# Stores of the casting passes on SyncE's queue, output rows normalised one block behind, and another order at the start

**Profile.** One profiled execution on the slowest core, in us unless ns is written; L12 is line 12 of the kernel. 1 busy time (PEld: TensorE's weight loads), 2 busy tenths in 40 slices (PEclk: granted clock), 3 DMA queues, 4 the chain that ended last, 5 costly groups with the idle time before them and its releaser, 6 DMA issues.

```text
span 4387.3 us, 72796 instructions; the slowest of 8 cores (4359.4 to 4387.3 us)
## 1 busy us (share of the span) xinstructions
PE 4230.1 (96%) x25332; PEld 1966.7 (45%) x25332; DVE 2064.5 (47%) x3247; ACT 1578.7 (36%) x2568; POOL 251.9 (6%) x633
## 2 busy tenths in 40 slices
PE   4988999999999999999999999999999999999997
PEld 2444444444444444444444444444444444444443
DVE  2464534554345543465444653446434554345533
ACT  3235223363332532336242352325333362223622
POOL 1100002000010000100001000000001000010000
PEclk8999999999999999999999999999999999999998
DMA  8785668886555412552245422453225521345212
GB/s 177 172 197 133 150 144 210 187 174 152 127 187 150 128 65 82 172 150 96 77 159 150 141 77 77 142 150 115 77 106 185 145 105 68 130 143 156 71 71 85
DMA packets 188003, 579.60 MB, mean 132 GB/s; under 512 B 32928, under 2 KB 99200, under 8 KB 144128
## 3 DMA queue, kind: packets, MB, share of 16 engines
q1 hardware_dynamic: 157872, 446.63, 33.2%
q0 software_dynamic: 28544, 123.87, 13.3%
q10 hardware_dynamic: 1232, 4.46, 0.3%
HBM read 518.37 MB, written 128.05 MB: 147 GB/s over the span
## 4 chain that ended last, share of the span: by engine, by line
PE 88%; DMA 4%; DVE 3%; issue 2%; ACT 2%; SPq 0%; DVEq 0%; POOL 0%; ACTq 0%; POOLq 0%
PE ps L593 58%; PE ps L566 15%; PE ps L930 5%; PE ps L743 5%; PE ps L1112 3%; DMA tmp_t<-xp 1%; DVE tmp_t L256 1%; DMA tmp_t<-x 1%; DMA gls<-tmp_t 1%; ACT tmp_t L250 1%; DVE tmp_t L253 1%; PE ps L998 1%; PE ps L763 1%; PE ps L764 1%; DMA wring<-wblk 1%
## 5 line engine op out<-in xcount | busy, mean ns | idle before, releaser
L593 PE MATMUL ps<-hT,wring 128*128 128x512 bf16 x9216 | 2092.9, 380 | 22.7 <-DVE co L260 6.0
L593 PEld LDWEIGHTS ps<-hT,wring 128*128 128x128 bf16 x9216 | 890.5, 98 | 1104.6 <-issue 74.8
L253 DVE TENSOR_TENSOR tmp_t<-ps,tmp_t 128x512 f32<-128x512 f32 (+1 forms) x720 | 456.8, 638 | 1309.6 <-PE ps L593 1180.8
L250 ACT ACTIVATE tmp_t<-ps 128x512 f32<-128x512 f32 (+2 forms) x948 | 542.0, 587 | 978.7 <-PE ps L593 655.4
L566 PE MATMUL ps<-hT,wring 128*128 128x512 bf16 x3072 | 699.4, 382 | 16.5 <-ACT tmp_t L250 13.6
L250 ACT ACTIVATE tmp_t<-ps,pc 128x512 f32<-128x512 f32 (+1 forms) x432 | 277.3, 646 | 972.1 <-PE ps L593 914.7
L566 PEld LDWEIGHTS ps<-hT,wring 128*128 128x128 bf16 x3072 | 294.4, 98 | 350.2 <-issue 34.6
L250 ACT ACTIVATE tmp_t<-co 128x512 bf16<-128x512 f32 x256 | 157.2, 627 | 441.3 <-DVE co L260 429.6
L253 DVE TENSOR_TENSOR tmp_t<-tmp_t 128x512 f32<-128x512 f32 (+2 forms) x292 | 188.3, 645 | 184.2 <-ACT tmp_t L250 168.0
L743 PE MATMUL ps<-wring 128*32 128x512 bf16 (+1 forms) x4608 | 241.2, 362 | 17.5 <-DVE tT L253 5.1
L250 ACT ACT_TABLE_LOAD x155 | 198.9, 1283 | 147.6 <-PE ps L593 32.4
(11 more groups left out here) (107 smaller groups left out, 2528.8 us busy)
## 6 DMA issues: line engine op xcount, KB each, us to landing
wring<-wbf SPq DMA_DIRECT2D x204, 1024.0 KB, 5.9
wring<-wblk POOLq DMA_DIRECT2D x68, 1024.0 KB, 13.9
wbf<-wring SPq DMA_DIRECT2D x68, 1024.0 KB, 14.3
wring<-glp SPq DMA_DIRECT2D x288, 135.0 KB, 4.0
wring<-cwd SPq DMA_DIRECT2D x128, 256.0 KB, 5.0
tmp_t<-xp SPq DMA_DIRECT2D x56, 512.0 KB, 6.0
glp<-tmp_t POOLq DMA_DIRECT2D x128, 128.0 KB, 2.9
x<-tmp_t POOLq DMA_DIRECT2D x32, 512.0 KB, 6.4
```

The lines of the kernel that those rows point to most:

```text
L250: S.op("act", lambda e: e.activation(out=out, in_=in_, func=func, **kw), reads=reads, writes=writes)
L253: S.op(eng, lambda e: e.tensor_tensor(out=out, in0=in0, in1=in1, op=op), reads=reads, writes=writes)
L593: ins = e.matmul(outs[i], lhsT=wk(sl[i], kk, jj * 128), rhs=rr[i][:, kk, 0:NT], start=(kk == 0), stop=(kk == 7))
```

**Old kernel.**

- time, median of 3 runs: 4384.3 us (4381.9 to 4389.05)
- the profiled execution: its own time: 4388.95 us
- its span on the slowest core (6): 4387.3 us
- spans of the eight cores: 4359.4 to 4387.3 us
- TensorE busy: 4230.1 us (96%)
- VectorE / ScalarE / GpSimd busy: 47% / 36% / 6%
- chain that ended last: share of TensorE: 88%
- span 0-40, 40-80, 80-120 us: TensorE busy: 13.4, 19.3, 31.4 us
- span 40-80, 80-120, 120-160 us: granted clock: 0.74, 0.81, 0.90
- span 360-440 us: TensorE busy, granted clock: 65.9 us of 80, 0.91
- span 4340-4390 us: TensorE busy: 18.8 us

**Reference program.**

```python
def mixer_layer(x, ...):                                  # D_MODEL 1024, bf16 products on the chip
    h = rmsnorm(x, norm_g)
    (a_b, a_c, a_x, a_z, b_in, b_z, c_u, c_v, c_z, g_a, g_b, g_c) = split(h @ w_in)   # 13 x 1024 columns
    y_a = a_b * causal_dwconv(prev_a, a_c * a_x, conv_a_w) * silu(a_z)                # 3 taps
    glu = b_in[..., :W_B] * sigmoid(b_in[..., W_B:])
    y_b = silu(layernorm(causal_dwconv(prev_b, glu, conv_b_w) + conv_b_b)) * silu(b_z)  # 31 taps
    v = layernorm(gelu(c_v))                              # an output of the sample group
    y_c = gelu(c_u) * chunk_spatial_mix(v, w_s, b_s) * silu(c_z)
    m = sum(sigmoid(g_k + gate_b[k]) * (y_k @ w_branch[k]))
    return x + m @ w_out, ...                             # and the last rows of the convolutions' inputs
y_prompt = rmsnorm(x after both layers, final_g)          # (16, 2048, 1024); y_sample (8, 64, 1024)
```

**Patch.** The stores of the passes over the first pair (GLU outputs, x after layer 0, v of the sample, the outputs of layer 1) go to SyncE's queue; those of the other passes stay on GpSimd's. In `Out`, the reciprocal, the scaling and the release of a row block's buffers come one block later, after the next block's addition and sum of squares. At the start five row blocks are loaded first instead of eight, the first weight load waits for the second row block instead of the third, the first four blocks are normalised together with ScalarE and VectorE taking turns, and in the first GLU stage the four gate projections of the first weight block come before the first value projection. The two LayerNorm rows for the sample's v are loaded at the start of the v stage, into buffers of their own.

```diff
@@ -401,6 +401,7 @@
                 P.tile = {"t0": tiles[2 * pr], "t1": tiles[2 * pr + 1], "s": None}
                 P.groups = [[TL[0], SS], [TL[1]]] if pr == 0 else [[TL[0]], [TL[1]]]
                 P.pend = {}
+                P.sq = "sp" if pr == 0 else "pool"
                 passes.append(P)
         for pi, P in enumerate(passes):
             P.nxt = passes[pi + 1] if pi + 1 < len(passes) else None
@@ -606,10 +607,14 @@
             return oa, ob
 
 
-        def row_rstd(r, xr, res, junk, jres):
+        def row_sq(xr, res, junk, jres):
             g = st_new()
-            ACT(junk, xr, AF.Square, res, jres + (("st", g, 0),), scale=1.0 / 32.0, accum_out=ST(g, 0)[0:r, :])
+            r = junk.shape[0]
+            ACT(junk, xr, AF.Square, res, tuple(jres) + (("st", g, 0),), scale=1.0 / 32.0, accum_out=ST(g, 0)[0:r, :])
             ACT(ST(g, 1)[0:r, :], ST(g, 0)[0:r, :], AF.Sqrt, (("st", g, 0), "epsc"), (("st", g, 1),), bias=epsc[0:r, 0:1])
+            return g
+
+        def row_rec(g, r):
             RECIP(ST(g, 2)[0:r, :], ST(g, 1)[0:r, :], (("st", g, 1),), (("st", g, 2),))
             return ST(g, 2)[0:r, :], ("st", g, 2)
 
@@ -634,7 +639,10 @@
             tps = []
             for i, (seg, s, xr, res) in enumerate(rows):
                 xv, xres = xn_buf(seg, s)
-                ACT(xv, xr, AF.Copy, res + (("st", g, 2),), xres, scale=ST(g, 8 + i)[0:R_, :])
+                if both and i % 2:
+                    TS(xv, xr, ST(g, 8 + i)[0:R_, :], ALU.mult, res + (("st", g, 2),), xres)
+                else:
+                    ACT(xv, xr, AF.Copy, res + (("st", g, 2),), xres, scale=ST(g, 8 + i)[0:R_, :])
                 tps.append(lambda seg=seg, s=s: transpose(N, seg, s))
             return tps
 
@@ -665,36 +673,54 @@
             return i
 
 
+        def glu_gate(grp, pg, t1):
+            for seg in grp:
+                ACT(tv(seg, t1), pg[seg.k][0], AF.Sigmoid, pg[seg.k][1], (TR(seg, t1),))
+
+        def glu_value(P, T, j, pa, t1):
+            l = P.l
+            t2 = tm.one()
+            for seg in P.groups[T]:
+                NT = seg.NT
+                aa, ra = pa[seg.k]
+                gl = tb(seg, t2)[:, 0:NT]
+                TT(gl, aa, tv(seg, t1), ALU.mult, ra + (TR(seg, t1),), (TR(seg, t2),))
+                if not seg.smp:
+                    q, ti = P.tile[seg.k]
+                    last = ti == TPS - 1
+                    dst = glp.ap()[l, q, j][:, KB - 1 + ti * TS_:KB - 1 + ti * TS_ + TS_]
+                    DMA(dst, gl, (TR(seg, t2),), (("glp", l, q, ti, j),), "gl%d" % (j % 4), eng=P.sq)
+                else:
+                    last = True
+                    DMA(gls.ap()[l, j][:, KB - 1:KB - 1 + SAMP], gl, (TR(seg, t2),), (("gls", l, j),),
+                        "gs%d" % (j % 2), eng=P.sq)
+                if last:
+                    TT(seg.gfin[:, j, :], aa[:, NT - (KB - 1):NT], tv(seg, t1)[:, NT - (KB - 1):NT], ALU.mult,
+                       ra + (TR(seg, t1),), (R(seg, "gfin"),))
+            tm.give(t1, t2)
+            glu_done.add((P.i, T, j))
+
         def stage_glu(P):
             l = P.l
             du = 0
             for T, grp in enumerate(P.groups):
+                gates = {}
                 for j in range(NCH):
                     h, jj = j // 4, j % 4
...
+                    if P.i == 0 and j == 0 and T == 0:
+                        for i in range(4):
+                            bb = proj(P, grp, ("bg", 0), i)
+                            gates[i] = tm.one()
+                            glu_gate(grp, {seg.k: (bank_ap(bb[seg.k], seg.NT), PSR(bb[seg.k])) for seg in grp}, gates[i])
+                    if j in gates:
+                        bb = proj(P, grp, ("ba", h), jj)
+                        pa = {seg.k: (bank_ap(bb[seg.k], seg.NT), PSR(bb[seg.k])) for seg in grp}
+                        t1 = gates[j]
+                    else:
+                        pg, pa = proj2(P, grp, ("bg", h), ("ba", h), jj)
+                        t1 = tm.one()
+                        glu_gate(grp, pg, t1)
+                    glu_value(P, T, j, pa, t1)
                     if T == 1 and jj == 3:
                         wfree(P, ("bg", h))
                         wfree(P, ("ba", h))
@@ -915,6 +941,13 @@
         def stage_cv(P):
             l = P.l
             s0, s1 = wslot(P, ("cv", 0)), wslot(P, ("cv", 1))
+            bc = []
+            if SS in P.groups[0]:
+                for src in (ln_c_g, ln_c_b):
+                    i2 = tm.pair()
+                    a2, r2 = prow(i2)
+                    DMA(a2[0:SAMP, :], src[l].partition_broadcast(SAMP), (), r2, plane())
+                    bc.append(i2)
             for grp in P.groups:
                 for seg in grp:
                     r = seg.rows
@@ -957,13 +990,11 @@
                             res + (("st", g, 2), ("st", g, 5)), ores)
                         if seg.smp:
                             COPY(seg.v(s)[0:r, :], ga, res, seg.vres(s))
-                            for src, op in ((ln_c_g, ALU.mult), (ln_c_b, ALU.add)):
-                                i2 = tm.pair()
+                            for i2, op in zip(bc, (ALU.mult, ALU.add)):
                                 a2, r2 = prow(i2)
-                                DMA(a2[0:r, :], src[l].partition_broadcast(r), (), r2, plane())
                                 TT(ga, ga, a2[0:r, :], op, res + r2, res)
                                 tm.give(i2, i2 + 1)
-                            DMA(nvs[l], ga, res, (), "nv", eng="pool")
+                            DMA(nvs[l], ga, res, (), "nv", eng=P.sq)
                         tm.give(i, i + 1)
             wfree(P, ("cv", 0))
             wfree(P, ("cv", 1))
@@ -1099,7 +1130,8 @@
             def run(self):
                 P, l, N = self.P, self.P.l, self.P.nxt
                 so = [wslot(P, ("o", 0)), wslot(P, ("o", 1))]
-                late = []
+                self.late = []
+                second = None
                 for n, (seg, s) in enumerate(self.rows):
                     r = seg.rows
                     self.fetch()
@@ -1123,25 +1155,39 @@
                     TT(xr, xr, ps[0:r, b2 * 512:b2 * 512 + D], ALU.add, res + PSR(b2, b2 + 1), res)
                     if l == 0:
                         r0 = row0(seg, P, s)
-                        DMA(x1[r0:r0 + r, :], xr, res, (("x1", r0),), "xw%d" % (n % 4), eng="pool")
-                        late.append((n, prep_rows(N, [(seg, s, xr, res)])[0]))
+                        DMA(x1[r0:r0 + r, :], xr, res, (("x1", r0),), "xw%d" % (n % 4), eng=P.sq)
+                        g = row_sq(xr, res, *xn_buf(seg, s))
                     else:
                         xi = tm.one()
-                        rs, rr = row_rstd(r, xr, res, tmp_t[0:r, xi * TW:xi * TW + 512].bitcast(BF16), TRB(xi))
+                        g = row_sq(xr, res, tmp_t[0:r, xi * TW:xi * TW + 512].bitcast(BF16), TRB(xi))
                         tm.give(xi)
-                        ga, gres = prow(self.gf)
-                        STT(xr, xr, rs, ga[0:r, :], ALU.mult, ALU.mult, res + gres + (rr,), res)
-                        DMA(ydst(seg, P, s), xr, res, (), "y%d" % (n % 4), eng="pool")
-                        if self.tps:
-                            self.tps.pop(0)()
-                    tm.give(i, i + 1)
-                    while late and late[0][0] <= n - 2:
-                        late.pop(0)[1]()
+                    if second is not None:
+                        second()
+                    second = lambda n=n, seg=seg, s=s, i=i, xr=xr, res=res, g=g: self.row_end(n, seg, s, i, xr, res, g)
+                    if self.tps:
+                        self.tps.pop(0)()
+                    while self.late and self.late[0][0] <= n - 2:
+                        self.late.pop(0)[1]()
+                second()
                 if self.gf is not None:
                     tm.give(self.gf, self.gf + 1)
                 assert not self.tps
                 if N is not None:
-                    N.pend = {2 * i + 1: [t] for i, (_, t) in enumerate(late)}
+                    N.pend = {i: [t] for i, (_, t) in enumerate(self.late)}
+
+            def row_end(self, n, seg, s, i, xr, res, g):
+
+                P, N = self.P, self.P.nxt
+                rs, rr = row_rec(g, seg.rows)
+                if P.l == 0:
+                    xv, xres = xn_buf(seg, s)
+                    ACT(xv, xr, AF.Copy, res + (rr,), xres, scale=rs)
+                    self.late.append((n, lambda: transpose(N, seg, s)))
+                else:
+                    ga, gres = prow(self.gf)
+                    STT(xr, xr, rs, ga[0:seg.rows, :], ALU.mult, ALU.mult, res + gres + (rr,), res)
+                    DMA(ydst(seg, P, s), xr, res, (), "y%d" % (n % 4), eng=P.sq)
+                tm.give(i, i + 1)
 
         def run_pass(P):
             stage_glu(P)
@@ -1166,8 +1212,8 @@
         P0 = passes[0]
         rows0 = seg_rows(P0)
         tm.give(t_id)
```

(23 more changed lines are left out.)

**Outcome.** The edit saved 0.59% of the run time.

The change makes the kernel faster: the ratio of its time to the time before is 0.9941, 95% interval [0.9927, 0.9956], so some 26 us (19 to 32) of 4391.52 us; the medians of nine runs each are 4365.84 us and 4391.52 us.

What follows compares the result with a forecast made beforehand. The prediction took TensorE to bound the kernel nearly everywhere, with gains only where it stands still: 10 (start) + 9 (v stage) + 8 (end) + 6 (middle output stages) = 33 us, so 4351 us, 4333 to 4372 in 8 of 10 cases.

Steps and rivals of the forecast that it cites:

- the v stage: First pass: ScalarE waited 17.41 us for the store of v, TensorE with it; moving the store should give back 8 to 10 us.
- the start: TensorE's stall of 21.83 us near the start, while VectorE waited for GLU stores, should shorten but not go; 10 us counted.
- first half: At the start: on SyncE's queue the first GLU stores land early, so TensorE's stall of 21.83 us shortens.
- past the casts: First pass's v stage: the store of v, past the weight casts and the prefetched LayerNorm rows, gives back 8 to 10 us.
- The second half: At the start: SyncE's first convolution load waits for the sample's cached history (57.4 us to land), later stores behind it.
- The end and layer 1: Layer 1's output stages, normalised one block behind: 8 us gained at the end, 6 us in the three middle ones.
- the three middle output stages: Layer 1's output stages before the last: the lag that cost TensorE 5.6 us in the second pass; 6 us together.
- a term of 14 us: Layer 1's output stages: the forecast's 8 us at the end and 6 us in the three middle ones, taken together.
- the sum: Whole kernel: 10 us at the start, 9 in the v stage, 8 at the end, 6 in middle output stages: 33 us.

**Why the prediction was right, and where its reasons were not.**

The forecast was a gain of 33 us, to 4351 us (4333 to 4372); measured were 26 us, 4365.84 us. Direction and size hold, the size in part by luck: the v stage gave 5.9 us more than was counted, and the start 5.9 us less. The reason given for the v stage does not hold, that for the start holds only in its first half, and one cost was missed.

**Main cause.** No single part carries the gain. By stages, as medians of the cores, 14.9 us were won in the first pass between the v stage and the output stage, 7.1 us at the end of the kernel, 6.2 us in the second pass's output stage and 4.1 us at the start, of which 1.6 us were left by the end of the first pass's v stage. In the first of these TensorE had waited 12.6 us for ScalarE, which waited for the store of v; that wait is down to 1.8 us, and the granted clock from 360 to 440 us is 1.00 where it was 0.91. Against that, the first output stage of layer 0 takes 5.6 us longer and each of the three later ones 1.9 us. Together the median core's span fell by 20.2 us and the slowest core's by 25.4.

**The v stage: counted 9 us, got 14.9, for another reason.** The forecast was that the store gains by getting "past the casts" of the weights on GpSimd's queue, and this step failed. In the 8 us in which that store was issued, GpSimd's queue took 5.6% of the DMA engines' time and SyncE's 95.9%: five write-backs of bf16 weights, 1 MB each, released all at once when two small loads ahead of them on SyncE at last had buffers. With the loads prefetched and the store left on GpSimd's queue, the write-backs ran earlier and the store landed in 2.9 us instead of 11.9; the stretch fell by 10.4 us. With only the store moved to SyncE's queue, where program order puts it ahead of the write-backs, it fell by 9.1 us. Each part finds most of the same stall, so their gains do not add: with everything but the stores' queue changed the stretch took 245.1 us, the same as with everything. The prefetch also costs: alone it made the second pass 8.4 us longer in the same stretch, and in the changed kernel this stretch is 3.7 us longer than before; why was not settled. Nor was why the prefetch alone stays 4.5 us above the full change in the first pass.

That write-backs from SyncE's queue held up a store on GpSimd's agrees with the Trainium skill, DMA: Bandwidth & Descriptors, section Issuing engines are not separate DMA queues, by which DMAs started by ScalarE, SyncE or GpSimd run on the same 16 DMA engines and interleave: 11.9 us among the write-backs and 2.9 us without them, both from GpSimd. On the same page the Trainium skill, section Issuing engine by pattern, calls SyncE's path generally faster than GpSimd's; here 256 KB took 2.9 us from GpSimd and 3.5 us from SyncE, there with write-backs issued right behind it, so this pair does not show it.

**The start: counted 10 us, got 4.1, and kept 1.6.** The forecast was that the GLU stores land early on SyncE's queue, so that TensorE's stall shortens, and that only the cached history for the sample still holds up the rest. The first half holds. The first store landed 16 to 18 us after its issue on the eight cores, where it had taken 35 to 40 us, and with everything as changed but the stores back on GpSimd's queue 30 to 34 us; TensorE's stall fell from 21.9 to 16.2 us. The step that failed is the size: a stall that was 5.7 us shorter brought the first convolution forward by 4.1 us and the last v matmul of the first pass by 1.6 us. Nor does that gain hang on the stores: with the stores moved alone the convolution began 1.2 us earlier than before, and with all but the stores' queue changed 3.5 us earlier, so most of it seems to come with the new order at the start, which was not tried alone. Nor is it clear of the spread: with the same start and layer 0's rows normalised in their own turn the convolution began at 142.7 us, as before.

The second half fails too. With the history copied ahead of the weight casts it landed in 18.3 us instead of 60.4, and TensorE's stall moved only from 15.6 to 14.7 us on core 0. What the stall waits for in its place is the second GLU store: issued at 42.90 us, it gave its buffer back only at 71.26 us, in a stretch in which the DMA engines were 0.97 busy with casts, stores and loads. ScalarE and VectorE stand for want of buffers, and TensorE behind them. What keeps the first convolution from beginning earlier stays open.

**The end and layer 1: right, but for the second pass.** Predicted were, from normalising and storing layer 1's rows one block behind (the lag), 8 us at the end and 6 us in the three middle output stages. After the last matmul the last normalisation now takes 4.7 us (4.5 forecast, 12.8 before). With layer 1's lag undone alone the end grew by 8.1 us and the three output stages by 2.4, 1.8 and 1.8 us: 14.1 us in all, a term of 14 us, measured. In the second pass the stage gained 6.2 us, and the stores alone gave 2.8 of it, which the forecast did not have; with the lag kept and the stores back on GpSimd's queue it took 37.7 us on cores 0 to 3, as before, so there the lag pays only together with the stores.

**What the sum left out: layer 0.** The forecast looked at the lag only where it helps. In layer 0 a block's normalised rows go on to TensorE as a transpose for the next pass. With the lag, VectorE does the reciprocal of block n only after the addition of block n + 1, and the addition waits for that block's row load; TensorE, in program order, stands at the transpose. The timeline of the changed kernel in the first pass's output stage:

```profile
648.51 1.22 DVE L253 TENSOR_TENSOR tmp_t<-tmp_t,ps 128x1024 f32<-128x1024 f32 x1 [11.23 <-DMA tmp_t<-xp]
649.65 0.15 DVE L268 RECIPROCAL st_s<-st_s 128x1 f32<-128x1 f32 x1
...
651.27 1.13 ACT L250 ACTIVATE ya<-tmp_t,st_s 128x1024 bf16<-128x1024 f32 x1
...
652.65 1.01 PE L658 MATMUL ps<-ident,ya 128*128 128x128 bf16 x8 [7.83 <-ACT ya L250]
```

VectorE waits 11.23 us for the next block's row, and only then come the reciprocal, the scaling and TensorE's transpose, 7.83 us late. With layer 0 normalised in the block's own turn again, the later output stages of layer 0 went from 31.5 to 29.6 us, and the kernel was some 9 us faster than as changed (0.9923 of the time before, interval 0.9893 to 0.9953): about as much as lies between the 33 us forecast and the 26 us measured. In the first output stage only 2.9 of the 5.6 us came back. That run kept the other part of the lag, the release of a block's buffers one block later, and VectorE waited there for two row loads on seven of the eight cores (13.3 us on core 0) where before it had waited for one (9.2 us); whether this is the rest was not tried alone.

**What to carry to other kernels.**

A lag of one block paid here where the result leaves the chip, and cost where another engine consumes it in program order, because the lag ties block n to the arrival of block n + 1; set it by consumer, not by loop. A store that lands late is not explained by the queue it is on alone: look at what all queues moved in those microseconds, and at what a blocked load on an in-order issuing engine has dammed up behind it. Before adding the gains of several parts, ask whether they remove the same wait, and follow a shortened stall to the stages behind it before counting it as gained.

**What the runs showed of the hardware.**

A 256 KB store landed in 2.9 us from GpSimd's queue and in 3.5 us from SyncE's where the engines were free of write-backs or it stood ahead of them, and in 11.9 us from GpSimd's among five write-backs of 1 MB; the first GLU store of 128 KB took 16 to 18 us at the start on SyncE's queue, with the engines 0.97 busy, and 35 to 40 us on GpSimd's in the kernel before, issued behind six weight casts. That two loads of 256 KB without a buffer can hold back 5 MB of write-backs for some 20 us (first issued at 364.47 us, and at 341.80 with the loads prefetched), and then let them loose on an unrelated store, was not expected.
